# The entry of a mixture of experts: one row tile is handled apart from the other three, and its place among the last projection's products is changed

## The edit

The products of the output projection, the transposes and the routing come in a new order (`TAIL`). Row tiles 0 to 2 are chosen on their own; seven eighths of the last product (`wo2` 7) run behind the routing of row tile 2, and the choice of the three stands in DVE's order ahead of that product's residual. Their 24 products of `rows` are spread around the routing and the ranks of row tile 3, whose 8 products come last. Two products with zeros open the two banks. The choice compares all pairs of the 4 groups and of the 4 experts in each group at once, instead of taking a maximum three times; ranks and counts of row tile 3 use the sum of the front masks. The gates' arithmetic, the split of expert 0's second weight chunk and the numbering of tiles and places come later: the numbering in the experts 1, 2 and 3, the early places in expert 4, and GpSimd's lists of slots after the gathers of experts 7, 8 and 9 instead of 5. The `fill` products are gone. Expert 0's products use other banks.

```diff
-        WO2 = [(0, 2, 1), (3,), (4, 6, 5), (7,)]
-        for t in range(NT):
-            ORDER.extend(("wo2", i, "dve") for i in WO2[t])
-            if t == 2:
-
-                ORDER.append(("route", 0, "dve"))
-            if t >= 1:
-                ORDER.extend(("zT", 2 * (t - 1) + n, "act") for n in range(2))
-        ORDER.extend(("zT", 6 + n, "act") for n in range(2))
-        ORDER.extend(("route", t, "dve") for t in range(1, NT))
-        jobs("rank", 1, "dve")
+        TAIL = [("wo2", 0), ("wo2", 2), ("wo2", 1), ("wo2", 3), ("zT", 0), ("wo2", 4), ("zT", 1), ("route", 0), ("wo2", 6), ("wo2", 5),
+                ("route", 1), ("zT", 2), ("route", 2), ("wo2", 7), ("rank", 0), ("zT", 3), ("route", 3), ("rank", 1)]
+        for name, i in TAIL:
+            if name == "zT":
+                ORDER.extend(("zT", 2 * i + n, "act") for n in range(2))
+            else:
+                ORDER.append((name, i, "dve"))
...
-                if e == 5:
-                    list_slots()
+                if 7 <= e < 10:
+                    list_slots(e - 7)
...
+                if t == 0:
+                    act.activation(none_r, ones[:, 0:1].to_broadcast([P, 4 * CAP]), ACT.Copy, scale=0.0).then_inc(h_squared, 1)
+                z_transposed(t)
+            act.wait_ge(psum_filled, filled("route", NT - 1))
+            round_half(2)
             act.wait_ge(g_shift, 1)
             act.activation(q4[0], q4[1], ACT.Exp).then_inc(g_exp, 1)
-            act.wait_ge(psum_filled, filled("route", NT - 1))
-            round_half(2)
-            act.wait_ge(e_shift, 1)
-            act.activation(r4[1], r4[2], ACT.Exp).then_inc(e_exp, 1)
             round_half(3)
...
+            def normed_rows(t):
                 dve.wait_ge(z_squared, t + 1)
                 rstd(rs_z[:, t:t + 1], ss_z[:, t:t + 1])
                 k_inner = lambda a: a.rearrange("p (q k) -> p q k", k=KD)
                 V.scalar_tensor_tensor(out=xn[:, t, :].rearrange("p (k q) -> p q k", k=KD), in0=k_inner(h[:, t, :]), scalar=rs_z[:, t:t + 1],
                                        in1=k_inner(gain_ffn), op0=ALU.mult, op1=ALU.mult).then_inc(z_normed, 1)
-                if t >= 2:
-                    logits_of(t - 2)
-            logits_of(NT - 2)
-
-
-            t4 = lambda a: a.unsqueeze(2).to_broadcast([P, NT, 4])
-            n4 = lambda a: a.unsqueeze(1).to_broadcast([P, NT, 4])
-            ts4 = lambda a: a.unsqueeze(1).to_broadcast([P, NT, 16])
+
+            def chosen(lo, hi):
+
+                n = 5 * (hi - lo)
+                v, p_, b_ = sets[:, 5 * lo:5 * hi, :], pairs[:, 5 * lo:5 * hi], beaten[:, 5 * lo:5 * hi, :]
+                link(tt(p_, v.unsqueeze(2).to_broadcast([P, n, 4, 4]), v.unsqueeze(3).to_broadcast([P, n, 4, 4]), ALU.subtract))
+                link(tt(p_, p_, tie.unsqueeze(1).to_broadcast([P, n, 4, 4]), ALU.is_gt))
+                link(V.tensor_reduce(out=b_, in_=p_, axis=AX.X, op=ALU.add))
+                link(ts(gmask[:, lo:hi, :], places_of(lo, hi)[:, :, 0, :], 0.0, ALU.is_equal))
+                V.scalar_tensor_tensor(out=by_group(e64[3], lo, hi), in0=places_of(lo, hi)[:, :, 1:5, :], scalar=1.5, in1=of_group(lo, hi),
+                                       op0=ALU.is_lt, op1=ALU.mult).then_inc(mask_ready, 1)
+
+            def first_selected(part, lo, hi):
+
+                dve.wait_ge(psum_filled, filled("rank", part))
+                ranks = bank_of("rank", part)[:, 16 * lo:16 * hi].rearrange("p (t n) -> p t n", n=16)
+                link(V.scalar_tensor_tensor(out=rank_away[:, lo:hi], in0=e64[3][:, lo:hi, 0], scalar=AWAY, in1=ranks[:, :, 0],
+                                            op0=ALU.mult, op1=ALU.add))
+                tt(sel[:, lo:hi, :], place_away.unsqueeze(1).to_broadcast([P, hi - lo, CAP]),
+                   rank_away[:, lo:hi].unsqueeze(2).to_broadcast([P, hi - lo, CAP]), ALU.is_equal).then_inc(first_ready, 1)
+                V.tensor_copy(x64[:, lo:hi, :], ranks).then_inc(dve_drained, 1)
...
+            for i in (0, 2, 1):
+                residual("wo2", i)
+            normed_rows(0)
+            residual("wo2", 3)
+            normed_rows(1)
             dve.wait_ge(index_ready, 1)
             dve.wait_ge(tok_ready, 2)
             V.tensor_copy(place, place_i[:, :])
             ts(place_away, place_i[:, :], AWAY, ALU.add)
-            link(V.tensor_copy(tok_f, tok_id[:, :]))
-            logits_of(NT - 1)
-            dve.wait_ge(*drained("route", NT - 1))
-
-            def first_max(mask, top, src, t_a, t_b):
-
-                link(V.tensor_reduce(out=top, in_=src, axis=AX.X, op=ALU.max))
-                link(tt(t_a, src, t4(top), ALU.is_equal))
-                link(tt(t_a, t_a, n4(desc), ALU.mult))
-                link(V.tensor_reduce(out=t_b, in_=t_a, axis=AX.X, op=ALU.max))
-                link(tt(mask, t_a, t4(t_b), ALU.is_equal))
-
-            gmask, esel, top1, top2, e2 = q4[2], q4[3], q4[4], q4[5], q4[6]
-            first_max(gmask, r4[3], lg, q4[7], r4[4])
...
+            V.tensor_copy(tok_f, tok_id[:, :])
+            residual("wo2", 4)
+            logits_of(0)
+            residual("wo2", 6)
+            residual("wo2", 5)
+            logits_of(1)
+            normed_rows(2)
+            logits_of(2)
+            dve.wait_ge(*drained("route", 2))
+            chosen(0, 3)
+            dve.wait_ge(mask_ready, 1)
+            V.tensor_reduce(out=m_front, in_=e64[3][:, 0:3, :].rearrange("p t n -> p n t"), axis=AX.X, op=ALU.add).then_inc(mask_ready, 1)
+            residual("wo2", 7)
+            first_selected(0, 0, 3)
+            normed_rows(3)
+            logits_of(3)
+            dve.wait_ge(*drained("route", 3))
+            chosen(3, NT)
+            link(V.tensor_reduce(out=r4[3], in_=lg, axis=AX.X, op=ALU.max))
             tt(q4[1], lg, t4(r4[3]), ALU.subtract).then_inc(g_shift, 1)
...
+            dve.wait_ge(mask_ready, 3)
+            tt(m_all, m_front, e64[3][:, 3, :], ALU.add)
+            for n in range(2):
+                ins = V.scalar_tensor_tensor(out=by_group(e64[1 + n], 0, NT), in0=places_of(0, NT)[:, :, 1:5, :], scalar=float(n),
+                                             in1=of_group(0, NT), op0=ALU.is_equal, op1=ALU.mult)
+            link(ins)
+            first_selected(1, 3, NT)
             for n in range(2):
                 ins = tt(tok_of[:, n, :, :], e64[1 + n], tok_f.unsqueeze(2).to_broadcast([P, NT, 16]), ALU.mult)
-
+            dve.wait_ge(*drained("rank", 1))
             for n in range(2):
-                ins = tt(e64[6 + n], ranks, e64[1 + n], ALU.mult)
+                ins = tt(e64[6 + n], x64, e64[1 + n], ALU.mult)
...
-            split_half(2)
             split_rows(0, (0,))
-            split_half(3)
+            link(tt(e64[0], e64[2], e64[1], ALU.subtract))
+            link(tt(e64[0], e64[0], le, ALU.mult))
+            V.tensor_reduce(out=r4[2], in_=e64[0], axis=AX.X, op=ALU.add).then_inc(e_shift, 1)
             split_rows(0, (1,))
             dve.wait_ge(psum_filled, filled("index", 0))
             link(V.tensor_copy(n16[0], bank_of("index", 0)[:, 16:32]))
             V.tensor_copy(idx_first[:, :], bank_of("index", 0)[0:CAP, 0:NE]).then_inc(dve_drained, 1)
+            split_half(2)
+            dve.wait_ge(g_exp, 1)
+            link(V.tensor_reduce(out=r4[7], in_=q4[0], axis=AX.X, op=ALU.add))
+            link(V.reciprocal(r4[7], r4[7]))
+            dve.wait_ge(e_exp, 1)
+            link(ts(r4[8], r4[1], 1.0, ALU.add))
+            link(V.reciprocal(r4[8], r4[8]))
+            link(tt(gw[:, 0, :], r4[8], r4[7], ALU.mult))
+            link(tt(gw[:, 1, :], gw[:, 0, :], r4[1], ALU.mult))
+            split_half(3)
...
+                if e == 1:
+                    number_tiles()
                 if e == 2:
+                    number_slots()
+                if e == 3:
+                    rows_of_tiles()
+                if e == 4:
                     early_slots()
...
+            mask = e64[3].rearrange("p t n -> p (t n)")
+
+            def rank_front():
+
+                pe.wait_ge(masks_ready, 1)
+                pe.wait_ge(mask_ready, 1)
+                b = claim("rank", 0)
+                mm(b[:, 0:48], before[:, :], mask[:, 0:48], True, False)
+                mm(b[:, 16:48], ones[:, :], mask[:, 0:32], False, False)
+                mm(b[:, 32:48], ones[:, :], mask[:, 0:16], False, True).then_inc(psum_filled, 1)
+
+            def rank_last():
+
+                b = claim("rank", 1)
+                pe.wait_ge(mask_ready, 2)
+                mm(b[:, 48:64], ones[:, :], m_front, True, False)
+                pe.wait_ge(mask_ready, 3)
+                mm(b[:, 48:64], before[:, :], mask[:, 48:64], False, True).then_inc(psum_filled, 1)
+
+            def last_and_route():
+
+                b = claim("route", 2)
+                w = claim("wo2", 7)
+                for k in range(KD):
+                    if k == 1:
+                        pe.wait_ge(*drained("zT", 5))
```

(174 more changed lines are left out.)

13 lines of the change are left out of this document (1 added, 12 removed).

## What the kernel has to compute

```python
def hierarchical_moe(zn, rg_w, rg_b, re_w, re_b, w1, w3, w2):
    ...
    g_logits = (z @ rg_w).astype(f32) + rg_b.astype(f32)
    g_prob = jax.nn.softmax(g_logits, axis=-1)
    g_idx = jnp.argmax(g_logits, axis=-1)
    g_gate = jnp.take_along_axis(g_prob, g_idx[:, None], axis=1)
    e_logits = jnp.einsum('td,dge->tge', z, re_w).astype(f32) + re_b.astype(f32)
    e_sel = jnp.take_along_axis(e_logits, g_idx[:, None, None], axis=1)[:, 0]
    top_v, top_i = lax.top_k(e_sel, TOP_K_IN_GROUP)
    top_w = jax.nn.softmax(top_v, axis=-1)
    ...
    for e in range(N_EXPERTS):
        hid = jax.nn.silu(z @ w1[e]) * (z @ w3[e])
        out = out + comb[:, e:e + 1] * (hid @ w2[e])
    return out.reshape(b, s, d)
```

## Baseline

| | |
|---|---|
| median of 3 runs | 805.48 us (804.72 to 808.55) |
| the profiled execution | 805.8 us, span 803.7 us |
| busy: PE, DVE, ACT, POOL | 778.9, 609.0, 426.6, 97.2 us |
| HBM read, written | 167.00 MB, 17.95 MB |
| granted TensorE clock, mean | 0.991 |

### One profiled run, no edit

How to read it: one execution, slowest core, us unless ns; L and a number is a source line. 1 busy time by engine, 2 the same in 40 slices (tenths; PEclk the granted TensorE clock), 3 DMA queues, 4 the chain that set the end, 5 groups by cost and what they waited for, 6 DMA issues and landing times.

```text
span 803.7 us, 9931 instructions
## 1 busy us (share of the span) xinstructions
PE 778.9 (97%) x3967; PEld 611.4 (76%) x3967; DVE 609.0 (76%) x825; ACT 426.6 (53%) x473; POOL 97.2 (12%) x151
## 2 busy tenths in 40 slices
PE   6999999999999999999999999999999999999994
PEld 4588987889988888888767887777777777777763
DVE  5869999996465493571457468999989899988967
ACT  3564634223375122353444134777878878878742
POOL 5000110010000000000010000226201011000560
PEclk9999999999999999999999999999999999999998
DMA  8714145954885426332030386999999999999982
GB/s 244 228 50 161 33 131 131 127 160 172 302 311 185 159 81 258 105 105 106 0 106 1 112 320 240 359 396 347 329 378 399 398 401 399 398 389 408 362 148 105
DMA packets 46751, 181.68 MB, mean 226 GB/s; under 512 B 9520, under 2 KB 15728, under 8 KB 40240
## 3 DMA queue, kind: packets, MB, share of 16 engines
q1 hardware_dynamic: 37536, 155.46, 53.9%
q0 software_dynamic: 6528, 20.43, 9.2%
q10 hardware_dynamic: 2640, 5.13, 1.7%
HBM read 167.00 MB, written 17.95 MB: 230 GB/s over the span
## 4 chain that ended last, share of the span: by engine, by line
PE 92%; DVE 4%; DMA 1%; ACT 1%; issue 1%; SPq 0%; DVEq 0%
PE bank L1743 88%; PE bank L1746 5%; DVE areg L1077 1%; DMA hreg<-in_x_dram 1%; DMA slot<-in_w_in_dram 1%; DVE slot_r L1077 1%; DVE areg_r L1077 0%; DVE hreg L1077 0%; ACT greg_r L903 0%; DVE slot L1081 0%; DVE greg_r L1077 0%; ACT greg L896 0%; DVE slot L1077 0%; ACT greg L913 0%; DVE greg L1077 0%
## 5 line engine op out<-in xcount | busy, mean ns | idle before, releaser
L1743 PE MATMUL bank<-slot_r 128*128 128x512 f32 (+1 forms) x672 | 206.4, 371 | 0.0
L1743 PE MATMUL bank<-slot_r,greg_r 128*96 128x512 f32 (+1 forms) x416 | 153.0, 393 | 0.0
L1743 PEld LDWEIGHTS bank<-slot_r 128*128 128x128 f32 x672 | 122.2, 188 | 21.9 <-issue 0.4
L1077 DVE TENSOR_TENSOR slot_r<-slot,kvreg_r 128x2048 fp32r<-128x2048 f32 x48 | 109.4, 2285 | 14.7 <-ACT kvreg_r L933 14.3
L1077 DVE TENSOR_TENSOR slot_r<-slot,ureg_r 128x2048 fp32r<-128x2048 f32 x48 | 109.3, 2285 | 8.2 <-ACT ureg_r L933 7.6
L933 ACT ACTIVATE kvreg_r<-slot 128x2048 fp32r<-128x2048 f32 x48 | 91.8, 1914 | 20.1 <-PE bank L1743 20.1
L933 ACT ACTIVATE ureg_r<-slot 128x2048 fp32r<-128x2048 f32 x48 | 91.9, 1915 | 16.9 <-PE bank L1743 16.9
L1743 PEld LDWEIGHTS bank<-slot_r,greg_r 128*96 128x96 f32 (+1 forms) x416 | 71.3, 172 | 23.6 <-issue 0.5
L1077 DVE TENSOR_TENSOR slot_r<-slot,slot_r 128x2048 fp32r<-128x2048 f32 x35 | 78.6, 2287 | 12.2 <-ACT slot_r L740 9.7
L1743 PE MATMUL bank<-ureg_r,greg_r 128*96 128x512 f32 x256 | 83.3, 396 | 0.0
L1743 PE MATMUL bank<-kvreg_r,greg_r 128*96 128x512 f32 x256 | 83.3, 396 | 0.0
(11 more groups left out here) (286 smaller groups left out, 1234.9 us busy)
## 6 DMA issues: line engine op xcount, KB each, us to landing
slot<-in_exp_w_dram SPq DMA_DIRECT2D x48, 2048.0 KB, 16.7
slot<-in_w_in_dram SPq DMA_DIRECT2D x5, 2048.0 KB, 8.0
slot<-in_x_wkv_dram SPq DMA_DIRECT2D x4, 2048.0 KB, 10.9
y_d<-greg ACTq DMA_DIRECT2D x13, 384.0 KB, 10.1
gate_d<-greg POOLq DMA_DIRECT2D x16, 256.0 KB, 3.5
greg<-gate_d SPq DMA_DIRECT2D x2, 2048.0 KB, 7.4
slot<-in_w_out_dram SPq DMA_DIRECT2D x2, 2048.0 KB, 10.0
slot<-in_x_wq_dram SPq DMA_DIRECT2D x2, 2048.0 KB, 10.0
```

The source lines that it names most:

```text
L1077: return V.tensor_tensor(out=o_, in0=a, in1=b, op=op)
L1743: return nc.tensor.matmul(o_, lhsT=l_, rhs=r_, start=first, stop=last)
```

## On the chip

Change in run time: +0.57%.

The changed kernel takes 810.22 us, the median of 4 runs (808.85 to 811.29), against 805.1 us for the kernel before (804.12 to 808.55): a ratio of 1.0057, 95% interval 1.0039 to 1.0075. It is slower by some 5 us. Its profiled execution took 808.85 us, with a span of 806.8 us. The stages ahead of the change ran 1.6 us shorter in this execution, so positions are best counted from the first product of the output projection (423.49 us before, 421.88 us after); from there to the end it is 380.2 us before and 384.9 us after, 4.7 us more.

The account below looks back on a forecast made before the run. TensorE was taken to bound the kernel before and after the change. The entry would save 6.0 - 2.5, or 3.5 us, with 0.5 us taken back by clock, VectorE and DMA: 802.5 us, range 799.8 to 806.0.

Parts of the forecast that it names:

- The entry would lose 3.5 us of waits and filling products: At the entry before expert 0: 6 us of choices on VectorE, covered by unread products, shrink to 2.5 us, 3.5 us off.
- the 2.5 us that were expected to stay exposed: At the entry: about 0.9 us before row tile 3's transposes, 0.8 its choice, 0.3 last ranks, 0.5 products with zeros.
- What the entry saves arrives at the end, as TensorE runs the experts without a gap: In the experts, 17.69 us each: the entry's saving arrives almost whole if VectorE and the weight stream keep up.
- The idle DMA time ahead of expert 0 would absorb the chunks' later start: Before expert 0: the last z store, which lets two chunks start, comes about 6 us later; idle DMA time should absorb it.
- The clock may fall for want of the filling products, for 2 to 4 us: At the entry: without filling products a clock dip would strike work that counts, for 2 to 4 us.
- The strongest way to slower: Clock falls in last product and rows, doubling 4.8 and some 3.7 us; ends near 810.5 us; any slower outcome 0.07.
- Numbering in experts 1 to 3 would fit into VectorE's lead: Experts 1 to 3: numbering adds some 7 us to VectorE, busy 36.12 of 40 us, against a 5 to 7 us lead.
- The DMA engines are full at 400 GB/s in the experts: In the experts: full DMA engines may take back some saving; 0.5 us allowed for this, clock and numbering together.

## Afterwards

### Why the prediction was wrong

The prediction was 802.5 us (799.8 to 806.0), 3 us faster; measured were 810.22 us against 805.1 us, 5 us slower. Its steps:

**The entry would lose 3.5 us of waits and filling products.** Right, and more: the way from the first product of the output projection to expert 0's first product fell from 70.35 to 65.33 us, by 5.0 us. Of the 2.5 us that were expected to stay exposed, about 0.9 us did: 0.20 us ahead of row tile 3's transposes (expected 0.9), 0.24 us at the last ranks (0.3), 0.44 us for the products with zeros (0.5), and nothing for the choice of row tile 3 (0.8).

**What the entry saves arrives at the end, as TensorE runs the experts without a gap.** This is the step that failed. TensorE had no gap in the experts because everything it needed was early, and one thing was early by very little and only in quiet DMA time: the rows of expert 1, which an indirect transfer gathers from DRAM once the row lists are read. In the kernel before it was issued 72.2 us after the first product of the output projection, when the DMA engines were busy for 0.14 of the time, and landed in 4.1 us, 2.4 us before TensorE turned to it. In the changed kernel it was issued at 67.7 us by the same count, in the midst of two weight chunks of 2 MB, took 11.7 us, and TensorE stood idle for 5.5 us. This is the main cause of the loss: with that gather replaced by a plain earlier transfer of the same size (of the wrong rows, so only its times count), expert 0 ended 7.7 us earlier than in the changed kernel, and the kernel took 803.64 us against 804.87 us before. With the two chunks held back until the gather had landed, the gather took 5.3 us. With the two chunks moved onto it in the kernel before, it took 10.5 us there, and that kernel lost 6.4 us. Of the 11.7 us, 1.2 are not the chunks': GpSimd's instruction for the gather took 2.17 us instead of 0.99 us in the changed kernel, with the chunks held back too, and why is open.

**The idle DMA time ahead of expert 0 would absorb the chunks' later start.** Its sign was wrong. The chunks did move into that time (they started 5.3 us later, counted from the first product of the output projection), but the time was in use: it was the gather's. The prediction had counted the quiet stretch as slack of the weight stream and never asked which small transfer lived in it. The Trainium skill, in "DMA: Bandwidth & Descriptors", section "Queues, rings and completion order", says that each DMA engine takes turns, packet by packet, between the queues that have work. The traces agree with it. The gather has 96 packets of 4 KB, 6 for each of the 16 DMA engines if they are dealt out evenly, and the chunks beside it have packets of 16 KB; a packet of each takes 0.22 and 0.61 us in the median, so that six turns of both make 5.0 us, as an estimate, and the gather's packets in fact ran for 5.2 us (1.8 us in the kernel before). The rest of the lateness lies ahead of the first packet, which came 5.4 us after the issue instead of 1.7 us; beyond the 1.2 us of GpSimd's instruction, the cause of that is not shown.

**The clock may fall for want of the filling products, for 2 to 4 us.** The size was right and the place wrong. The granted clock stayed at 1.00 through the whole new entry, 470 to 500 us. It fell at the end of the 5.5 us of idle time (0.54 and 0.61 in the two stretches of 4 us from 500 to 508 us), and that cost 2.8 us: with 20 unread products in the wait the clock stayed at 1.00 and the kernel ended 2.8 us earlier, in one run. This agrees with the Trainium skill, "TensorE: Matmul & The Clock Gate", Part 1, by which a gate lets through part or all of the clock's pulses according to how busy TensorE has been. The strongest way to slower that was named, 810.5 us through two falls of the clock at the entry, came near the measured 810.22 us by luck: neither fall happened.

**Numbering in experts 1 to 3 would fit into VectorE's lead.** Nearly. TensorE waited 0.9 us ahead of expert 3 and 0.6 us ahead of expert 5, with a little slow work behind each, 1.9 us in all. With the numbering alone put back, those waits were gone and the kernel took 807.71 us, against 805.99 us before in the same runs. The prediction had 0.5 us for this, the clock and the DMA engines together.

**The DMA engines are full at 400 GB/s in the experts.** Read, and not followed up. Without the gather's wait expert 0 ended 5.0 us ahead of before, the chunks took 21.5 us to land between 700 and 760 us (15.9 us in the changed kernel), and near the end TensorE lost 2.0 us to them. So the 5.0 us of the entry were never there to be had in full: in that kernel 0.8 us went to the next gather, 1.9 us to the numbering and 2.0 us to the weight stream, and it ended level with the profiled execution of before. Holding the two chunks, which left the DMA engines without work for some 8 us, made the end 7.3 us later than before even though expert 0 ended 4.9 us early. How much of that belongs to GpSimd's lists of slots, during which the DMA engines moved only 314 GB/s (600 to 620 us) at a share of 1.01, was not tried.

How the changed kernel's remaining parts would have to be arranged to keep the 5.0 us was not tried. Putting both the chunks behind the gather and the numbering back took 810.25 us, since the numbering's 6.4 us on VectorE then delayed expert 0's gated product.

### What to carry to other kernels

Before a stage is pulled ahead, list the small transfers that it triggers and look at what the DMA engines will be doing at the new time of issue, not at the old one: a gather of 0.4 MB went from 4.1 to 11.7 us when it left 4.5 us earlier and two weight chunks 5.3 us later. A stretch in which the DMA engines are quiet is slack only if nothing short and urgent runs in it. And where TensorE, VectorE and the weight stream are all near their limits, an earlier start of one is worth no more than the lead that the other two have; here, without the wait for the gather, 5.0 us at expert 0 had shrunk to nothing by expert 15.

### What the runs showed of the hardware

- An indirect gather of 96 rows of 4 KB landed in 4.1 us with no other transfer on its way, in 5.3 us in the changed kernel with the weight chunks held back, in 10.5 to 11.8 us beside two or three loads of 2 MB, and in 9 to 17 us in the experts, where the engines move up to 400 GB/s. A plain transfer of the same 384 KB from DRAM, issued by GpSimd at 485.01 beside the same loads, took 10.99 us: the lateness is not peculiar to the indirect form.
- In the changed kernel's idle time the granted clock read 1.00 from 496 to 500 us and 0.62 from there to 501.30. The work that then began ran at 0.50 (the lower of its two levels, 1.2 GHz) until 507 us, through 8 transposes and nearly all of 12 products of 128x512. The narrow products, transposes and ranks of the new entry did not lower it. In the kernel before, it was 1.00 through the last 4 us of the transposes and routing (474 to 478 us) and fell in the unread products behind them, to 0.66 from 478 to 480 us and 0.50 from 480 to 482 us.
- The DMA engines show a share of 1.01 with chunks landing in 12.0 us (changed kernel, 540 to 560 us, 397 GB/s) as well as in 29.0 us (chunks held back, 600 to 620 us, 314 GB/s). The share does not tell the margin; the landing time says more. From 700 to 760 us the median landing was 15.9 us in the changed kernel, 16.8 us in the kernel before, 19.5 us there with two chunks moved onto the gather and 19.7 us in the changed kernel with the numbering put back, all without a listed wait of TensorE in that stretch; it was 20.3 and 20.5 us in the two kernels with chunks held back, with a wait of 0.49 and 0.67 us, and 21.5 us without the gather of expert 1, with a wait of 1.84 us. It is no sharp limit: from 660 to 700 us the kernel with the numbering put back had 21.2 us and no wait.
